# Moving a quarter of the expert value rows from TensorE to VectorE

### What is the reference?

```python
def token_block(xt):                        # 128 tokens
    q = (xt @ wq).reshape(128, 8, 2, 128)
    s = einsum('thcd,hckd->thck', q, sub_keys)
    top_s, top_i = lax.top_k(s, 16)
    ...                                     # 16 best sums per head
    expert = i1 * 128 + i2
    w = softmax(best_s)
    act = gelu(einsum('thkd,td->thk', u[expert], xt))
    return einsum('thk,thkd->td', w * act, v[expert])
h = h + peer_ffn(rmsnorm(h), ...)
```

### What does the change do?

In units 0 to 6 every fourth row (b = 3, 7, ..., 31) has no diagonal and no matrix product any more; VectorE multiplies it by the weights and adds it to the residual tile `h` of its 128 tokens in SBUF, right after the product of the `u` row with the same number. These are 56 of 256 rows. The slots 3, 7 and 11 come free by VectorE in those units. In the last unit the split of rows stays; ScalarE's copy of the residual tile to PSUM ahead of it now waits for the 56 rows.

```diff
+VECTOR_EVERY = 4
 def v_on_pe(u, b):
-    return u < UNITS - 1 or b % GATHER_SLOTS in LAST_ON_PE
+    return b % VECTOR_EVERY != VECTOR_EVERY - 1 if u < UNITS - 1 else b % GATHER_SLOTS in LAST_ON_PE
 def pe_rows_before(u, b):
-    return u * UROWS + sum(v_on_pe(u, b_) for b_ in range(b))
+    return sum(v_on_pe(u_, b_) for u_ in range(u) for b_ in range(UROWS)) + sum(v_on_pe(u, b_) for b_ in range(b))
...
                     if (u, b) == (UNITS - 1, 0):
                         act.wait_ge(m_lo_ready, 2)
+                        act.wait_ge(v_dve_used, vec_rows_before(UNITS - 1, 0))
                         do(rows_on_vector, h[:, 1, :], ACT.Copy).then_inc(token_ready, 1)
...
                 if n:
                     dve.wait_ge(v_dve_used, n)
-                else:
-                    dve.wait_ge(token_ready, TT + 1)
-                ends = n + 1 == vec_rows_before(u, UROWS)
-                v.scalar_tensor_tensor(h[:, 1, :] if ends else rows_on_vector, v_slots[value_slot(u, b)], gatew[:, u * UROWS + b:u * UROWS + b + 1],
-                                       rows_on_vector, ALU.mult, ALU.add).then_inc(v_dve_used, 1)
+                before = after = h[:, u // PAIR_UNITS, :]
+                if u == UNITS - 1:
+                    before = rows_on_vector
+                    if n == vec_rows_before(u, 0):
+                        dve.wait_ge(token_ready, TT + 1)
+                    if n + 1 < vec_rows_before(u, UROWS):
+                        after = rows_on_vector
+                v.scalar_tensor_tensor(after, v_slots[value_slot(u, b)], gatew[:, u * UROWS + b:u * UROWS + b + 1],
+                                       before, ALU.mult, ALU.add).then_inc(v_dve_used, 1)
```

### What did one profiled run look like?

The page is one execution under the profiler, slowest core; times in us unless marked ns, Lnnn a source line. Parts: engine busy times, 40 slices in busy tenths (PEclk is TensorE's granted clock), DMA queues, the critical chain, the costliest instruction groups (busy, mean ns, idle before and its releaser), DMA issues.

```text
span 1638.3 us, 17534 instructions
## 1 busy us (share of the span) xinstructions
PE 1412.9 (86%) x6630; PEld 967.1 (59%) x6630; DVE 1020.1 (62%) x1845; ACT 534.0 (33%) x819; POOL 516.7 (32%) x553
## 2 busy tenths in 40 slices
PE   7999986977687777768766778999999999999998
PEld 6665655622232322223222336888999888699997
DVE  2255469566556566654652758677888466678863
ACT  3253320211122111111110315684444346354442
POOL 4000025566676666667566760000000000000000
PEclk9899998989898989879897999999999999999999
DMA  9323069899999999999899896424555554355542
GB/s 297 131 103 139 31 249 371 315 368 375 373 373 346 371 369 373 372 373 366 332 362 383 317 378 217 177 104 133 176 183 178 182 192 168 103 174 187 193 170 101
DMA packets 162723, 413.75 MB, mean 253 GB/s; under 512 B 11225, under 2 KB 57547, under 8 KB 162512
## 3 DMA queue, kind: packets, MB, share of 16 engines
q0 software_dynamic: 75632, 272.63, 43.8%
q1 hardware_dynamic: 86832, 139.94, 25.0%
q10 hardware_dynamic: 176, 0.07, 0.0%
HBM read 411.55 MB, written 1.05 MB: 252 GB/s over the span
## 4 chain that ended last, share of the span: by engine, by line
PE 59%; POOL 10%; issue 9%; DMA 8%; DVE 6%; another core or an unknown queue 5%; ACT 3%; DVEq 0%; SPq 0%; ACTq 0%; POOLq 0%
PE ps L1423 15%; PE ps L1268 10%; PE ps L809 7%; PE ps L1435 7%; POOL arena L3119 4%; PE ps L1156 3%; DMA arena<-in_peer_u,routes 3%; DVE arena L2665 2%; POOL ring L3130 2%; PE ps L1172 2%; PE ps L1139 2%; DMA ring<-in_peer_v,routes 1%; DMA reset<-in_peer_v,routes 1%; POOL wX L3130 1%
## 5 line engine op out<-in xcount | busy, mean ns | idle before, releaser
L2665 DVE SCALAR_TENSOR_TENSOR arena<-arena,ps 128x1024 f32<-128x1024 f32 x256 | 305.6, 1219 | 185.9 <-DMA arena<-in_peer_u,routes 139.8
L3119 POOL DMA_INDIRECT arena<-in_peer_u,routes x256 | 247.0, 965 | 133.8 <-issue 71.2
L1931 ACT ACTIVATE state<-cst,gatew 128x128 f32<-128x128 f32 x236 | 84.9, 395 | 469.0 <-remote 190.4
L2246 DVE TENSOR_TENSOR w_lo<-ring,w_hi 128x2048 fp32r<-128x2048 f32 x66 | 151.1, 2292 | 84.8 <-ACT w_hi L2060 84.8
L2060 ACT ACTIVATE w_hi<-ring 128x2048 fp32r<-128x2048 f32 x66 | 125.9, 1910 | 136.3 <-issue 71.8
L1268 PE MATMUL ps<-ring,state 128*128 128x512 f32 x308 | 148.0, 625 | 25.0 <-issue 20.9
L1268 PE MATMUL ps<-proj,state 128*128 128x512 f32 x160 | 91.5, 697 | 44.3 <-issue 37.4
L1268 PE MATMUL ps<-wX,state 128*128 128x512 f32 x156 | 89.5, 713 | 46.5 <-issue 31.4
L1268 PEld LDWEIGHTS ps<-ring,state 128*128 128x128 f32 x308 | 59.7, 200 | 110.1 <-issue 107.3
L1268 PE MATMUL ps<-mixed,state 128*128 128x512 f32 x156 | 82.9, 655 | 28.5 <-issue 19.0
L3130 POOL DMA_INDIRECT ring<-in_peer_v,routes x84 | 81.7, 973 | 69.3 <-remote 44.0
(11 more groups left out here) (509 smaller groups left out, 2491.9 us busy)
## 6 DMA issues: line engine op xcount, KB each, us to landing
ring<-in_ffn_w_up SPq DMA_DIRECT2D x22, 2048.0 KB, 8.8
ring<-in_ffn_w_down SPq DMA_DIRECT2D x10, 2048.0 KB, 7.7
ring<-in_even_w_in SPq DMA_DIRECT2D x7, 2048.0 KB, 8.2
ring<-in_w_in SPq DMA_DIRECT2D x6, 2048.0 KB, 16.4
ring<-in_odd_w_in SPq DMA_DIRECT2D x6, 2048.0 KB, 8.4
ring<-in_peer_wq SPq DMA_DIRECT2D x3, 2048.0 KB, 16.4
ring<-in_w_out SPq DMA_DIRECT2D x2, 2048.0 KB, 7.8
arena<-in_peer_u,routes POOLq DMA_INDIRECT x256
```

Source lines behind the costliest of these rows:

```text
L1931: do(diags[n % DIAGS], ident, ACT.Copy, scale=gatew[:, u * UROWS + b:u * UROWS + b + 1]).then_inc(diag_ready, 1)
L2246: v.tensor_tensor(w_lo[j % 2][:], w, w_hi[j % 2][:].bitcast(F32), ALU.subtract).then_inc(lo_ready, 1)
L2665: v.scalar_tensor_tensor(row, row, 1.0, token_tile(u // PAIR_UNITS), ALU.mult, ALU.mult, accum_out=dots[:, b:b + 1]).then_inc(u_used, 1)
L3119: pool.indirect_dma_start(arena[:, b % GATHER_SLOTS, :], None, a["peer_u"][0], route_of(u, b))\
```

### How fast was the old version?

| what | value |
|---|---|
| time, median of 3 runs | 1636.22 us (1633.3 to 1639.11) |
| the profiled execution, its time and its span | 1640.13 us, 1638.3 us |
| granted TensorE clock, mean | 0.939 |
| busy: TensorE, VectorE, ScalarE, GpSimd | 86%, 62%, 33%, 32% |
| `u` gathers, `v` rows on TensorE (of 256) | 256, 236 |

### What was predicted before the run?

The prediction took the flow of gathers to bound the expert units, with at most 37 us to regain. TensorE returning 25 to 30 us, less 5 to 10 us more waiting for VectorE, gave about -20 us: 1616 us, range 1596 to 1640.

### Faster or slower?

The kernel needs nearly the same time, 0.38% more.

| what | before | after |
|---|---|---|
| time, median of 9 runs each, taken side by side | 1637.65 us (1633.3 to 1640.75) | 1642.62 us (1639.94 to 1646.45) |
| ratio, 95% interval | | 1.0038 (1.0025 to 1.0051) |
| the profiled execution's span | 1638.3 us | 1643.4 us |
| granted TensorE clock, mean | 0.939 | 0.928 |
| busy: TensorE, VectorE, GpSimd | 86%, 62%, 32% | 82%, 66%, 33% |

The account below looks back on a forecast made before the run.

Parts of the forecast that it names:

- The bound by bytes: Expert units: a gather pair takes about 2.89 us, 2.72 with full DMA queues; over 218 pairs at most 37 us return.
- What holds the gathers up is mostly TensorE.: Expert units: at half clock a TensorE row takes 3.77 us, more than a gather pair, so slots fill and GpSimd waits.
- the 40.0 us of waits for an unnamed releaser: Value gathers in the expert units: their 40.0 us of waiting was read as waiting for late TensorE rows.
- VectorE's wait of 20.50 us for a transpose: VectorE in the expert units: its 20.50 us wait was read as a transpose standing behind late TensorE rows.
- The half clock (1.2 GHz) as the cause: TensorE rows in the expert units: 1.95 us at full clock keeps pace, 3.77 us at half clock falls behind.
- The 25 to 30 us given back: Value gathers' waits: with three rows in four, TensorE gives back 25 to 30 of the 40 us.
- VectorE's 10 us a unit "fit": VectorE per unit: 8 more operations of about 1.22 us add 10 us to some 54 in 90, which fits.
- the wait for it grows by 5 to 10 us: GpSimd's 15.1 us of waiting for VectorE grows by 5 to 10 us, as search bursts hold product slots longer.
- The rival that was named: Seven units: VectorE frees both slot kinds late, each losing 3 us more than TensorE returns; about 1655 us, chance of slower 0.18.

### Why was the prediction wrong: the slots waited for were free long before?

**The main cause.** The kernel got 0.38% slower (1642.62 against 1637.65 us, ratio 1.0038, interval 1.0025 to 1.0051) where a gain of 20 us was forecast. First, GpSimd's waits for value slots (the buffers of `v` rows) were not waits for TensorE's rows to end, so TensorE's relief gave back next to nothing. With VectorE's key search (best keys, sums and routes of the units ahead) left out of both kernels for six of the eight units, which takes VectorE's late products away, the kernel with the change took 1626.04 us and the one without 1628.22, only 2.2 us apart (ratios to the kernel before 0.9958, interval 0.9941 to 0.9974, and 0.9975, 0.9959 to 0.9992, which overlap). With the search kept, the waits changed their place: 24.8 us of stalls went, and 26.2 us of slower issues and 3.4 us of short gaps came. Second, the rows added to VectorE stand in line with its key search, and product slots (the buffers of `u` rows) come free late: GpSimd's waits for a product of VectorE that was only just done went from 10.5 to 36.2 us. Without the search those waits are gone, and so is the loss. Of the 671.5 us in which gathers are issued, 585 are the issuing itself, 1.25 us a gather; this is a floor that TensorE has no part in.

**The bound by bytes (a pair of gathers is 1.05 MB and takes 2.89 us, DMA share 0.96 and 0.92, so at most 37 us can come back).** It read a busy share as a limit. With value gathers of half the size the rate fell from 374 and 352 to 278 and 273 GB/s and the share to 0.83 and 0.81, and the time stayed at 0.9988 (0.9967 to 1.0009). Two issues of 1.24 us make 2.49 us of the 2.87 us that a pair took (671.5 us for 468 gathers); that floor could be read before the change, from the rows of the gathers: 0.94 us, again and again with 0.30 us ahead of it. Beyond it only the stalls, 86 us, could be had, and only from what causes them.

**"What holds the gathers up is mostly TensorE."** This is the step that failed. It took the 40.0 us of waits for an unnamed releaser for waits for TensorE, because TensorE's rows free those slots and are slow at the half clock. By the trace, in no stall of the kernel before was the row still running; it had ended at least 9.6 us earlier. The gather that went out at 494.59 us after 5.26 us of stalling needed a slot whose row had ended at 471.7. The updates of TensorE's row counter reached the records in a burst, at 494.33, 494.40 and 494.46 us, though its rows had ended every 1.7 to 2.6 us until 483.6; ScalarE, which needed word of the same row, went on at 494.42. VectorE's wait of 20.50 us for a transpose, read in the same way, is gone in the kernel after, and no time came of that.

**The half clock (1.2 GHz) as the cause.** In all 21 stalls at slots of TensorE's rows in the kernel before, the granted clock was full when the row in question ended. Around four of them it fell to half at 347.1, 381.2, 415.4 and 487.1 us, the stalls began at 348.5, 382.5, 418.2 and 489.3, and the rows waited for had ended at 328.7, 364.9, 397.8 and 471.7. In others it fell only after the stall had begun (at 524.6 us in the stall from 521.6 on). Ahead of the fall at 487.1 TensorE had been busy for 0.03 of 2.9 us; it got its next diagonal at 486.4, and ScalarE had done nothing for 10.8 us before making it. So the half clock stands beside these stalls and does not explain them. With less work for TensorE the mean granted clock fell from 0.939 to 0.928 and no time came of it.

**The 25 to 30 us given back.** The wait that was named did go away, from 40.0 to 5.6 us by the list of waits. But the stage did not get shorter by it: the time returned as 36.2 us of waits for VectorE's products (10.5 before) and as slower issues (issuing took 476.1 us for 469 gathers against 449.9 for 468). Stalls fell by 24.8 us in all, issuing and its short gaps grew by 29.6 us.

**VectorE's 10 us a unit "fit", and the wait for it grows by 5 to 10 us.** The size was wrong. The sum of busy times did fit (63 of 90 us), but VectorE works in order: an added row, a search step and a product follow one another, and its chained search steps wait themselves. Between 310 and 950 us VectorE's waits of over 1 us for an earlier instruction of its own, already done, summed to 78.1 us before (22 of them) and 117.2 us after (28). The length of the added rows is not what makes them: with rows of 8 columns they summed to 144.2 us, and without the search to 8.0, where 27 such waits of any length are left of 160 (one trace each). By the list of waits GpSimd's wait for VectorE grew from 15.1 to 46.2 us, by 31 us.

**Costs of the added rows themselves.** With their second operand in PSUM instead of SBUF, issues were as quick as before the change (GpSimd busy 516.7 us, against 542.3), and the kernel took 1.006 times the time of before (1.004 to 1.008). So the slowed issues are real, but without them GpSimd just waits longer; they do not explain the loss by themselves. How the 6 us divide between the length of the added rows and their place in VectorE's order is not settled: with rows of 8 columns, 0.22 us each instead of 1.28, the ratio was 1.002 (1.0004 to 1.0037), which overlaps the full change's interval, and GpSimd's waits for a product only just done were 35.7 us.

**The rival that was named** (VectorE frees both kinds of slots late, 1655 us) had half of the mechanism that came true, at a third of its size: product slots came free late, but no stall stood at a value slot that VectorE had held.

**What stays open** is why GpSimd, and VectorE in its chained steps, learn late of work that is done. Halving the updates of the engines (0.9989), adding updates (1.0007) and halving the value gathers' bytes (0.9988) changed neither the time nor, by much, those stalls (70.0, 69.0 and 54.7 us, against 64.1). Loading of instructions was tried by too few empty instructions to be excluded. For TensorE, whose ends are modelled in the trace, that the rows themselves ended late is unlikely but not excluded; VectorE's ends are not modelled, and it learns late in the same way. The updates with which the gathers report their own landing were not varied. That they are the cause is a conjecture; what speaks for it is only that VectorE had no such wait over 0.54 us after 1050 us, where nothing is gathered. So what keeps a gather at 1.41 to 1.45 us, above the 1.24 of its issue, is not settled.

### What carries over to other kernels?

Before relieving an engine that seems to hold buffers, look up when that buffer's last use ended, and compare it with the end of the wait; an unnamed releaser is not the engine that you suspect. In a flow of gathers, add up the issues first: here they made 87% of the stage, and neither a relieved consumer nor fewer bytes brought time. Work moved to an in-order engine stands in line with what is there; its share of the busy time does not tell what that costs.

### What did the runs show of the hardware?

- While gathers are under way, word of finished work comes late and in bursts, to GpSimd, ScalarE and VectorE. VectorE's wait for its own previous instruction has a median of 0.03 us, but 22 of 156 such waits between 310 and 950 us lasted over 1 us (the longest 9.5); of 86 after 1050 us none lasted over 0.54.
- A VectorE row with two large SBUF inputs slows an indirect gather's issue from 0.94 us to as much as 1.99. Of 100 issues that ran beside an added row 45 took over 0.95 us; with one of the inputs in PSUM it was 2 of 92. The Trainium skill, page "SBUF — State Buffer", section "Who interferes with whom", says that a VectorE instruction with two SBUF inputs contends with a GpSimd instruction that reads SBUF; this trace agrees, by 45 of 100 against 2 of 92 (a gather's row numbers stand in a tile in SBUF).
- TensorE's granted clock fell to its half level (0.50 from 487.1 to 500.7 us) after the engine had been busy for 0.03 of 2.9 us at the full one. In a stage fed by gathers a half-clock stretch can thus stand beside a stall without being its cause.
